# The scan's gate product as one matmul of a block-diagonal 128x128 weight

## The chip, the cores and the metric

The kernel runs on one core of a Trainium2 chip. The metric is the device time of one execution in microseconds (us). The profile is of one execution, taken by the hardware profiler; its span reaches from the first to the last instruction.

## The reference, cut to what matters

The reference is one layer of a diffusion backbone over 2048 latent tokens with 256 context tokens ahead of them, 1024 channels, in float32. After a norm and an input projection, two mixers read the tokens: (A) an RWKV-7 recurrence with 8 heads of 64 channels, in two directions, and (B) an RG-LRU recurrence over 512 channels, in two directions. Their outputs are blended, projected, and followed by a mixture of 16 experts. The change concerns the gates of (B):

```
def block_diag_linear(z, w, bias):
    b, t, _ = z.shape
    y = jnp.einsum('bthi,hij->bthj', z.reshape(b, t, LRU_BLOCKS, LRU_BLOCK_DIM), w)
    return y.reshape(b, t, LRU_WIDTH) + bias

def rglru_direction(xb, lp, d, h0):
    xc = causal_dwconv(xb.astype(jnp.float32), lp['conv_w'][d], lp['conv_b'][d])
    rg = jax.nn.sigmoid(block_diag_linear(xc, lp['wa'][d], lp['ba'][d]))
    ig = jax.nn.sigmoid(block_diag_linear(xc, lp['wx'][d], lp['bx'][d]))
    ...
```

There are 8 blocks of 64 channels, so each gate multiplies 64 channels by a 64x64 weight of their own. `a = exp(-8 * rg * softplus(-lam))` is the decay, `sqrt(1 - a*a) * ig * xc` the input, and `h = a * h + input` the recurrence.

## The kernel before, in words

The layer is one program in stages: entry (norm), inward (input projection and the operands of both mixers), scan, blend, outward (projection, router), choice and experts. Every engine has its own queue, written out by hand in the order in which it works; semaphores tie the queues together. `Steps` (L47) numbers the steps of one engine: `did` counts a step, `wait` makes another engine wait for it.

`scan` runs 18 iterations: each takes one of 9 groups of 256 tokens (the first is the context), in both directions, for four of the eight heads of (A), two of them in u = 0 and two in u = 1. `through` (L2382) calls `body` on each engine with two arguments: `a`, the iteration whose triangular systems are built and solved, and `c`, the one before it, whose states are carried through its four chunks. A body on TensorE is: begin0 (products L, Lt), begin1 and begin2 (the two joint products, L2468, u = 0 and 1 together), begin3 (tB, V), begin4 (tK), then five levels of `forward` (F) and `square` (W, T), which are the matmuls of L2453. VectorE evicts the joint products by L2787, four times for each u, and the second joint product waits for those of the first. Between them `states` puts the steps of the chunks, by the table `STATE_AT`: X of chunk 0 after begin0, Z after begin1, S and Y after begin2; X of chunk 1 after begin3, Z after begin4, S and Y after F1; chunk 2 after W1, F2, W2; chunk 3 after F3, W3, F4. All these matmuls are float32, of 64x64 weights, and come in pairs: one on partitions 0 to 63 and one on 64 to 127 (`HALVES`), each on a quarter of the array. Each float32 product is a weight load and a matmul twice over (two passes), so the profile counts twice as many as the code.

Mixer (B) is cut into 72 pieces of 128 channels (two blocks) by 256 tokens, four to an iteration: piece k = 4*it + chunk. ScalarE makes the window and the first tap, VectorE the other three (`taps`), which gives xc, a ring of two tiles [128, 256]. The gate products are part of the chunk's step X on TensorE (L2554): for u = 0 the gate r, for u = 1 the gate i, each into the columns 256 to 511 of bank 0 of that u. Their weights lie in `wbd`, [128, 2, 64]: block 2j on partitions 0 to 63, block 2j+1 on 64 to 127. ScalarE loads them by four DMAs (`load_weights`, L2648) once for each of eight pairs of j and direction, 9 pieces ahead of the next. The step X counts as done by the last gate matmul. ScalarE waits for it and copies X (L2628), later it takes the tanh of both gates (`gates`); the product S waits for that tanh. VectorE copies Z (L2813), updates the state S and works the recurrence of (B) off (`series`, `recur`). SyncE loads the next iteration's operands (L2398 to L2400) when tK's product of this one is done.

Of the kernel before, what the change touches and what calls it, by code (L numbers as in the profile page):

```python
# [14 lines left out]
P = 128  # L15
# [5 lines left out]
HD = 64  # L21
# [3 lines left out]
G = 256  # L25
# [104 lines left out]
HALVES = (slice(0, HD), slice(HD, P))  # L130
# [2151 lines left out]
def scan(nc, t, env):  # L2282
    with ExitStack() as ctx:
        n = Net(nc, ctx, "scan")
# [20 lines left out]
        bank = [[n.ps(f"b{u}{b}", [P, 512]) for b in range(4)] for u in U]  # L2305
# [11 lines left out]
        xc = late[:, first:first + 2 * G].rearrange("p (b c) -> p b c", b=2)  # L2317
        th, sq, la = (late[:, first + k * G:first + (k + 1) * G] for k in range(2, 5))
        large = n.sb("large", [P, G], I32)
        decay, gated, root = (n.sb(x, [P, RING, G]) for x in ("decay", "gated", "root"))  # L2320
        wbd = n.sb("wbd", [P, 2, HD])
        lc = n.sb("lc", [P, 6, 8])
        none = n.sb("none", [P, 4])

# [23 lines left out]
        s_root, s_wbd, s_cols, s_ctx, s_lat, s_z = (n.sem(f"lru_{x}") for x in ("sqrt", "weights", "columns", "context", "latents", "stored"))  # L2348
        s_y = [n.sem(f"y_stored{u}") for u in U]
        s_wp = n.sem("projection_loaded")  # L2350
        s_masks, s_sum, s_zero = n.sem("masks_loaded"), n.sem("mod_summed"), n.sem("state_zero")
# [6 lines left out]
        def blocks(x):  # L2358
            return x[:, :, :].rearrange("p d (c f) -> p (d c) f", f=HD)
# [22 lines left out]
        def through(eng, body):  # L2382
            body((0, 0, 0), None)
            for p in range(NG - 1):
                body((p * 2 + 1, 1, p), (p * 2, 0, p))
                body((p * 2 + 2, 0, p + 1), (p * 2 + 1, 1, p))
            body((LAST, 1, NG - 1), (LAST - 1, 0, NG - 1))
            body(None, (LAST, 1, NG - 1))

        @block.sync  # L2390
        def _(sp):
# [21 lines left out]
            def store(it):  # L2413
                for u in U:
                    ACc[u].wait(sp, "Y3", it)
                    for d in range(2):
                        for h in range(2):
                            dst = env["y"][d, bass.ds(it, 1), :, u * P + h * HD:u * P + (h + 1) * HD].rearrange("o (c s) v -> s (o c) v", s=HD)
                            sp.dma_start(dst, y[u][64 * h:64 * h + 64, 4 * d:4 * d + 4, :]).then_inc(s_y[u], 16)

            n_main = sum(k for _, k in CONST_SIZES)
            load(0, True, True)
            sp.dma_start(masks[:, :], t["consts"][:, n_main:n_main + len(MASKS) * P]).then_inc(s_masks, 16)
# [18 lines left out]
        def _(pe):  # L2442
# [91 lines left out]
            def state(u, c, step, a):  # L2534
                it, b, _ = a
                at = (c, 7 - c)
                every = [(d, h) for d in range(2) for h in HALVES]
                region = lambda to, k, d, h: bank[u][to][h, (2 * k + d) * HD:(2 * k + d + 1) * HD]
                blk = lambda x, d, h: blocks(x[u][b])[h, at[d], :]
                own = lambda x, d, h: aq[u][h, b, d, x * G + at[d] % 4 * HD:x * G + (at[d] % 4 + 1) * HD]  # L2540
                if step == "X":
                    if c:
                        DVc[u].wait(pe, f"Sb{c - 1}", it)
                    else:
                        DV[u].wait(pe, "W5", it)
                        DVc[u].wait(pe, "Sb3", it - 1)
                    for d, h in every:
                        nc.tensor.matmul(region(0, 0, d, h), blk(La, d, h), blk(V, d, h), start=True, stop=False)
                        nc.tensor.matmul(region(0, 0, d, h), own(0, d, h), S[u][h, c % 2, d, :], start=False, stop=True)
                    k = 4 * it + c  # L2550
                    DVt.wait(pe, "t3", k)
                    pe.wait_ge(s_wbd, 64 * (k // NG + 1))
                    for h in HALVES:
                        mm = nc.tensor.matmul(bank[u][0][h, G:2 * G], wbd[h, u, :], xc[h, k % 2, :], start=True, stop=True)  # L2554
                elif step == "Z":
                    ACc[u].wait(pe, f"X{c}", it)
                    for d, h in every:
                        mm = nc.tensor.matmul(region(1, 0, d, h), blk(Wf, d, h), X[u][h, d, :], start=True, stop=True)
                elif step == "S":
                    DVc[u].wait(pe, f"Z{c}", it)  # L2560
                    ACg.wait(pe, "ri"[u], 4 * it + c)
                    for d, h in every:
                        nc.tensor.matmul(region(0, 1, d, h), blk(tK, d, h), blk(V, d, h), start=True, stop=False)
                        mm = nc.tensor.matmul(region(0, 1, d, h), blk(tB, d, h), Z[u][h, d, :], start=False, stop=True)
                else:
                    for d, h in every:
                        nc.tensor.matmul(region(1, 1, d, h), blk(Lk, d, h), blk(V, d, h), start=True, stop=False)
                        nc.tensor.matmul(region(1, 1, d, h), own(1, d, h), S[u][h, c % 2, d, :], start=False, stop=False)
                        mm = nc.tensor.matmul(region(1, 1, d, h), blk(Lb, d, h), Z[u][h, d, :], start=False, stop=True)
                PEc[u].did(f"{step}{c}", mm)  # L2570

            def states(at, c):
                if c is not None and at in STATE_AT:
                    chunk, step = STATE_AT[at]
                    for part in ("SY" if step == "S" else step):
                        for u in U:
                            state(u, chunk, part, c)
# [19 lines left out]
            for u in U:  # L2597
                PE[u].start(pe)
                PEc[u].start(pe)
            pe.wait_ge(s_zero, 3)  # L2600
            through(pe, body)

        @block.scalar
        def _(act):
# [32 lines left out]
            def load_raw(j, part):  # L2637
                src = env["xb"][j * P:(j + 1) * P]
                if part == "context":
                    act.dma_start(raw[:, 0:CTX], src[:, 1:1 + CTX]).then_inc(s_ctx, 16)  # L2640
                else:
                    act.dma_start(raw[:, CTX:], src[:, LAT0:LAT0 + SEQ]).then_inc(s_lat, 16)

            def load_weights(g):
                j, d = g // 2, g % 2
                for m, name in enumerate(("lru_wa", "lru_wx")):
                    for h in range(2):
                        act.dma_start(wbd[64 * h:64 * h + 64, m, :], t[name][0, d, 2 * j + h]).then_inc(s_wbd, 16)  # L2648

            def window(k):  # L2650
                if k > LAST_PIECE:
# [33 lines left out]
            def gates(k):  # L2685
                j, d, m, i = lru_of(k)
                if k:
                    ACq.wait(act, "root", k - 1)
                else:
                    act.wait_ge(s_cols, 6)  # L2690
                ACg.did("r", act.activation(th[:, :], bank[0][0][:, G:2 * G], ACT.Tanh, scale=0.5, bias=lru_col(4, j, d)))
                if k >= RING:
                    DVs.wait(act, "scan", k - RING)
                ACg.did("i", act.activation(gated[:, k % RING, :], bank[1][0][:, G:2 * G], ACT.Tanh, scale=0.5, bias=lru_col(5, j, d)))
                if k % NG == NG - 1 and k < LAST_PIECE:
                    load_weights(k // NG + 1)
# [65 lines left out]
                s.start(act)  # L2762
            load_raw(0, "context")
            load_raw(0, "latents")
            act.wait_ge(s_zero, 3)
            load_weights(0)
            through(act, body)
            roots(LAST)
# [4 lines left out]
        def _(dve):  # L2773
# [130 lines left out]
                    states(f"W{m}", c)  # L2904

            dve.memset(none[:, :], 0.0).then_inc(s_zero, 1)
            for x, (src, by, plus) in enumerate(((sp8[:, 0, :], 0.5, 0.0), (sp8[:, 1, :], 0.5, 0.0), (sp8[:, 1, :], 1.0 / 12, 0.0), (sp8[:, 1, :], 1.0 / 12, -0.5),
                                                 (cols[:, COL["lru_ba"]:COL["lru_ba"] + 8], 0.5, 0.0), (cols[:, COL["lru_bx"]:COL["lru_bx"] + 8], 0.5, 0.0))):
                dve.tensor_scalar(lc[:, x, :], src, by, plus, ALU.mult, ALU.add).then_inc(s_cols, 1)
            for s in (DVt, DVi, DVq, DVs):  # L2910
                s.start(dve)
            for u in U:
                DV[u].start(dve)
                DVc[u].start(dve)
                dve.memset(S[u][:, 0, :, :], 0.0).then_inc(s_zero, 1)
            dve.wait_ge(s_zero, 3)
            dve.wait_ge(s_masks, 16)
            through(dve, body)
            series(LAST_PIECE)
# [83 lines left out]
def backbone_layer(nc, t, out, scratch):  # L3003
    with ExitStack() as ctx:
# [28 lines left out]
        with ExitStack() as inner:  # L3033
            m = Net(nc, inner, "rest")
            env["modsum"] = m.sb("modsum", [P, 4 * D])[:, :]
            with ExitStack() as ahead:
                m = Net(nc, ahead, "proj")
                m.sb("space", [P, KD, D])
                env["wp"], env["wp_lo"] = m.sb_both("lo", [P, KD, D])
            scan(nc, t, env)  # L3040
            with ExitStack() as inner2:
                m = Net(nc, inner2, "wo")
                env["wo"], env["wo_lo"] = m.sb_both("lo", [P, KD, D])
                blend(nc, t, env)
                outward(nc, t, env)
# [32 lines left out]
```

## Time and profile before

| | us |
|---|---|
| three runs | 4198.46, 4190.9, 4198.44 |
| median | 4198.44 |
| profiled execution, span | 4190.6 |
| scan's steady part, 1195 to 2390 of the span | 1195 |

The page gives the profiled execution by its span alone; the shortest of the three runs is 0.3 us above it.

| engine, whole span | busy us | share |
|---|---|---|
| TensorE matmuls | 3609.0 | 86% |
| TensorE weight loads | 3216.5 | 77% |
| VectorE | 2427.7 | 58% |
| ScalarE | 1876.2 | 45% |
| GpSimd | 1273.3 | 30% |

Busy time is that in which at least one instruction of the engine runs; matmuls overlap, so their durations add up to more. A wait or an idle time is named by what ended it; "issue" means that nothing that the profile shows ended it. The mean granted clock of TensorE over the span is 0.939.

### The profile page before, as it was taken

The page shows a single profiled execution, that of the slowest core. Times are in us where ns is not written, and L with a number is a line of the kernel's source. Part 1 is how long each engine was busy: PE and PEld are TensorE (multiplying, and loading weights), DVE is VectorE, ACT ScalarE, POOL GpSimd, SP SyncE. Part 2 cuts the span into 40 slices and gives each one's busy share as a digit, 9 for nine tenths or more (in the row PEclk, how much of TensorE's full clock was granted, in tenths as well). Part 3 has the DMA queues.
Part 4 walks back from the last instruction along what each step waited for, and adds up shares of the span by engine and source line. Part 5 has one row for each costly group of instructions (what it writes and reads, how often), then busy time and mean ns, then how long its engine had stood idle before and what let it go on. Part 6 is the DMA issues. An engine that isn't in the chain of part 4 may idle for free. (4 is left out here: it accounts for less than half of the span.)

```text
span 4190.6 us, 114323 instructions
## 1 busy us (share of the span) xinstructions
PE 3609.0 (86%) x50045; PEld 3216.5 (77%) x50045; DVE 2427.7 (58%) x4367; ACT 1876.2 (45%) x3279; POOL 1273.3 (30%) x1258
## 2 busy tenths in 40 slices
PE   5699999999777777777777678799399999999997
PEld 2578888888677777777777678777299999999987
DVE  3236676630047666767676765433567676666666
ACT  3246665631145554555454544233244344434454
POOL 1223333321056464556554245300101111010202
PEclk8899999999889999999999889899599999999999
DMA  5235555532333333333332267443366667676786
GB/s 171 68 120 177 188 175 170 170 130 72 112 76 92 84 84 80 86 100 86 84 93 66 63 194 224 138 141 115 102 197 206 206 206 216 194 216 200 230 288 226
DMA packets 565269, 612.66 MB, mean 146 GB/s; under 512 B 66018, under 2 KB 469284, under 8 KB 563748
## 3 DMA queue, kind: packets, MB, share of 16 engines
q1 hardware_dynamic: 515620, 493.82, 38.1%
q0 software_dynamic: 22688, 80.75, 6.5%
q10 hardware_dynamic: 26464, 30.77, 2.4%
q8 instruction: 395, 6.47, 0.7%
q14 instruction: 102, 0.84, 0.1%
HBM read 443.62 MB, written 161.50 MB: 144 GB/s over the span
## 5 line engine op out<-in xcount | busy, mean ns | idle before, releaser
L578 PE MATMUL moe_h<-moe_xt_hi,moe_w_hi 128*128 128x256 f32 x2048 | 582.6, 284 | 7.3 <-DVE moe_w_lo L430 3.4
L430 DVE TENSOR_TENSOR moe_w_lo<-moe_w_lo_whole,moe_w_hi 128x2048 fp32r<-128x2048 f32 x254 | 446.3, 1757 | 242.3 <-ACT moe_w_hi L646 195.5
L578 PE MATMUL moe_h<-moe_xt_lo,moe_w_hi 128*128 128x256 f32 x2048 | 580.3, 283 | 0.0
L578 PE MATMUL moe_h<-moe_xt_hi,moe_w_lo 128*128 128x256 f32 x2048 | 580.2, 283 | 0.0
L1963 PE MATMUL inward_pp<-u_u_hi,inward_w_hi 128*128 128x512 f32 (+1 forms) x1360 | 527.6, 388 | 20.6 <-POOL inward_w_lo L2123 20.6
L1963 PE MATMUL inward_pp<-u_u_lo,inward_w_hi 128*128 128x512 f32 (+1 forms) x1360 | 516.0, 379 | 0.0
L1963 PE MATMUL inward_pp<-u_u_hi,inward_w_lo 128*128 128x512 f32 (+1 forms) x1360 | 515.6, 379 | 0.0
L578 PEld LDWEIGHTS moe_h<-moe_xt_hi,moe_w_hi 128*128 128x128 f32 x2048 | 393.4, 192 | 18.3 <-issue 5.8
L578 PEld LDWEIGHTS moe_h<-moe_xt_lo,moe_w_hi 128*128 128x128 f32 x2048 | 393.5, 192 | 3.6
L578 PEld LDWEIGHTS moe_h<-moe_xt_hi,moe_w_lo 128*128 128x128 f32 x2048 | 393.4, 192 | 0.0
L486 POOL DMA_INDIRECT scratch_x<-moe_ys,moe_who x30 | 86.1, 2869 | 863.7 <-DVE moe_ys L752 746.7
L1963 PEld LDWEIGHTS inward_pp<-u_u_hi,inward_w_hi 128*128 128x128 f32 x1360 | 257.2, 189 | 79.8 <-POOL inward_w_lo L2123 20.8
L1963 PEld LDWEIGHTS inward_pp<-u_u_hi,inward_w_lo 128*128 128x128 f32 x1360 | 257.3, 189 | 48.8
L1963 PEld LDWEIGHTS inward_pp<-u_u_lo,inward_w_hi 128*128 128x128 f32 x1360 | 257.5, 189 | 46.5
L2453 PE MATMUL scan_b<-scan_F,scan_T 64*64 64x64 f32 x5760 | 220.3, 230 | 56.5 <-issue 50.4
L2453 PE MATMUL scan_b<-scan_W,scan_H 64*64 64x64 f32 x5760 | 213.7, 228 | 52.0 <-issue 36.3
L2087 ACT ACTIVATE inward_out<-inward_pp 128x512 f32<-128x512 f32 (+1 forms) x170 | 97.6, 578 | 358.9 <-PE inward_pp L1963 358.0
L2453 PEld LDWEIGHTS scan_b<-scan_F,scan_T 64*64 64x64 f32 x5760 | 198.7, 142 | 71.5 <-issue 63.9
L2453 PEld LDWEIGHTS scan_b<-scan_W,scan_H 64*64 64x64 f32 x5760 | 195.5, 143 | 65.8 <-issue 65.4
L628 ACT ACTIVATE moe_w_hi<-moe_w_lo_whole 128x2048 fp32r<-128x2048 f32 x127 | 241.4, 1901 | 7.8 <-DMA moe_w_lo_whole<-in_moe_w 5.6
L2964 POOL TENSOR_TENSOR scan_H<-scan_L,scan_masks 128x512 f32<-128x512 f32 x180 | 238.3, 1353 | 5.5 <-PE scan_b L2453 5.5
L646 ACT ACTIVATE moe_w_hi<-moe_w_lo_whole 128x1024 fp32r<-128x1024 f32 x127 | 134.5, 1059 | 227.8 <-PE moe_y L553 227.6
(397 smaller groups left out, 9893.0 us busy)
## 6 DMA issues: line engine op xcount, KB each, us to landing
moe_w_lo_whole<-in_moe_w SPq DMA_DIRECT2D x384, 512.0 KB, 5.1
scratch_ops<-inward_ops SPq DMA_DIRECT2D x72, 514.0 KB, 3.8
scan_over<-scratch_ops SPq DMA_DIRECT2D x72, 512.0 KB, 10.1
inward_w_lo_whole<-in_w_in SPq DMA_DIRECT2D x38, 512.0 KB, 4.5
scan_aq<-scratch_ops SPq DMA_DIRECT2D x36, 516.0 KB, 5.3
scratch_gates<-inward_out SPq DMA_DIRECT2D x64, 256.0 KB, 2.1
all_late<-in_w_mod POOLq DMA_DIRECT2D x32, 512.0 KB, 4.4
rest_modsum<-scratch_gates SPq DMA_DIRECT2D x64, 256.0 KB, 3.4
```

Source lines behind the costliest of these rows:

```text
L430: return nc.vector.tensor_tensor(x_lo, x, x_hi.bitcast(F32), ALU.subtract)
L486: pool.indirect_dma_start(rows, bass.IndirectOffsetOnAxis(w_[h][:, :], 0), ys[:, u, h, :], None, compute_op=ALU.add).then_inc(s_sc, 16)
L578: mm = nc.tensor.matmul(hb[ft % 2][m][:, 0:CAP], w_, x_, start=(k == 0 and part == 0), stop=(k == KD - 1 and part == 2))
L628: AC.did(f"{u}w13h{ft}", act.activation(w13_hi[:, to], w13[:, at], ACT.Copy))
L646: AC.did(f"{u}w2h{ft}", act.activation(w2_hi[:, to], w2[:, at], ACT.Copy))
L1963: mm = nc.tensor.matmul(pp[k % NB][:, 0:size], wx, ux, start=(kk_ == 0 and part == 0), stop=(kk_ == KD - 1 and part == 2))
L2087: act.activation(out[:, k % R, 0:size], pp[k % NB][:, 0:size], func).then_inc(s_ev, 1)
L2453: mm = nc.tensor.matmul(bank[u][to][other if across else h, k * HD:(k + 1) * HD], lhs(h, k), rhs(h, k), start=True, stop=True)
L2964: PO[u].did(f"H{m}", pool.tensor_tensor(four(H[u][(m - 1) % 3][:, :, :]), four(L[u][:, :, :]), masked(f"lev{m}t"), ALU.mult))
```

## The change

The weight tile becomes [128, 2, 128] and is set to zero once, at the scan's start, by VectorE; the DMAs write block 2j into the upper left quarter and block 2j+1 into the lower right one. The two matmuls on halves become one of the whole array, over all 128 partitions of xc. The zeroing is a fourth count of the semaphore `s_zero`, for which TensorE, ScalarE (ahead of its first weight load) and VectorE wait at the start.

```
-        wbd = n.sb("wbd", [P, 2, HD])
+        wbd = n.sb("wbd", [P, 2, P])
...
-                    for h in HALVES:
-                        mm = nc.tensor.matmul(bank[u][0][h, G:2 * G], wbd[h, u, :], xc[h, k % 2, :], start=True, stop=True)
+                    mm = nc.tensor.matmul(bank[u][0][:, G:2 * G], wbd[:, u, :], xc[:, k % 2, :], start=True, stop=True)
...
-            pe.wait_ge(s_zero, 3)
+            pe.wait_ge(s_zero, 4)
...
-                        act.dma_start(wbd[64 * h:64 * h + 64, m, :], t[name][0, d, 2 * j + h]).then_inc(s_wbd, 16)
+                        act.dma_start(wbd[64 * h:64 * h + 64, m, 64 * h:64 * h + 64], t[name][0, d, 2 * j + h]).then_inc(s_wbd, 16)
...
-            act.wait_ge(s_zero, 3)
+            act.wait_ge(s_zero, 4)
...
             dve.memset(none[:, :], 0.0).then_inc(s_zero, 1)
+            dve.memset(wbd[:, :, :], 0.0).then_inc(s_zero, 1)
...
-            dve.wait_ge(s_zero, 3)
+            dve.wait_ge(s_zero, 4)
```

## Rows read from the trace of the kernel before

**Rows 1.** Busy time by engine, scan's steady part; then granted clock, DMA share, GB/s.
```profile
1195.00:2390.00 1195.00, 915.71 (x32460) 870.26 (x32455) 815.39 (x1730) 644.74 (x1575) 624.09 (x634) 0.92 0.32 83
```
**Rows 2.** Waits in 1195 to 2390: who <- for whom, us in total, times, longest.
```profile
DVE scan_T L2800 <- PE scan_b L2453: 148.5, 73, 8.0
ACT scan_X L2628 <- PE scan_b L2554: 147.8, 92, 9.6
...
PE scan_b L2453 <- issue: 139.6, 99, 6.6
PE scan_b L2468 <- issue: 41.4, 18, 2.7
PE scan_b L2563 <- DVE scan_Z L2813: 30.1, 16, 3.3
```
**Rows 3.** The gate's instructions (median of 576), and one gate on TensorE's timeline.
```profile
L2554 PE MATMUL scan_b<-all_late,scan_wbd x576: 376/378/677, 1195.7 to 2386.9; 64*64 64x256 f32 x192
...
1612.13 0.65 PE L2554 MATMUL scan_b<-all_late,scan_wbd 64*64 64x256 f32 x4
1612.57 0.33 PE L2548 MATMUL scan_b<-scan_V,scan_La 64*64 64x64 f32 x4
```
**Rows 4.** TensorE's timeline in the blend: eight float32 passes, then the faster form.
```profile
2469.77 1.89 PE L1124 MATMUL blend_pg<-blend_sg,blend_g 128*128 128x256 f32 x8
...
2471.61 0.28 PE L1141 MATMUL blend_pm<-blend_z_lo,blend_w_hi 128*128 128x256 f32 x1
2471.73 0.28 PE L1141 MATMUL blend_pm<-blend_z_hi,proj_lo 128*128 128x256 f32 x1
```
**Rows 5.** TensorE's timeline in the inward stage, around a step of 64x128 weights.
```profile
614.49 0.39 PE L1963 MATMUL inward_pp<-u_u_lo,inward_w_hi 128*128 128x512 f32 x1
614.72 0.39 PE L1963 MATMUL inward_pp<-u_u_hi,inward_w_lo 128*128 128x512 f32 x1
615.04 0.48 PE L1937 MATMUL inward_pzw<-inward_low,inward_wst 64*128 64x256 f32 x1
...
615.36 0.38 PE L1937 MATMUL inward_pzw<-inward_low,inward_wst 64*128 64x256 f32 x1
...
615.57 0.38 PE L1937 MATMUL inward_pzw<-inward_low,inward_wst 64*128 64x256 f32 x1
...
615.80 0.38 PE L1937 MATMUL inward_pza<-inward_low,inward_wst 64*128 64x256 f32 x1
...
616.44 0.40 PE L1963 MATMUL inward_pp<-u_u_lo,inward_w_hi 128*128 128x512 f32 x1
```
**Rows 6.** TensorE's timeline in the outward stage, into a step of 128x16 weights.
```profile
2748.33 0.40 PE L1458 MATMUL outward_po<-outward_w_hi,outward_m_lo 128*128 128x512 f32 x1
2748.65 0.39 PE L1477 MATMUL outward_pl<-outward_xt,outward_ruler 128*16 128x256 f32 x1
```
**Rows 7.** TensorE's timeline in the scan, the first 64x64 matmul after a pause.
```profile
1614.18 0.27 PE L2548 MATMUL scan_b<-scan_V,scan_La 64*64 64x64 f32 x1 [1.17 <-issue]
```
**Rows 8.** TensorE's timeline at the lower clock, out of a 64x128 step.
```profile
256.37 0.63 PE L1937 MATMUL inward_pza<-inward_low,inward_wst 64*128 64x256 f32 x1
...
257.52 0.63 PE L1963 MATMUL inward_pp<-u_u_lo,inward_w_hi 128*128 128x512 f32 x1
```
**Rows 9.** Timelines of VectorE and TensorE between the two joint products.
```profile
1616.86 0.76 DVE L2787 TENSOR_TENSOR scan_W<-scan_b,scan_masks 128x256 f32<-128x256 f32 x2 [2.53 <-PE scan_b L2468]
...
1619.70 0.33 PE L2468 MATMUL scan_b<-scan_aq,scan_ob 64*64 64x128 f32 x2 [2.42 <-issue]
```
**Rows 10.** Timelines of SyncE's queue and TensorE, the next operands' transfers and after.
```profile
1630.36 0.56 SPq L2398 DMA_DIRECT2D scan_ob<-scratch_ops  x1
...
1645.43 0.38 PE L2548 MATMUL scan_b<-scan_V,scan_La 64*64 64x64 f32 x2 [6.24 <-issue]
```
**Rows 11.** Timelines of VectorE and TensorE at the start of the scan.
```profile
1118.64 0.39 DVE L2915 MEMSET scan_S<- 128x128 f32 x2 [0.29 <-issue]
...
1126.18 1.98 PE L2453 MATMUL scan_b<-scan_ob,scan_aq 64*64 64x64 f32 x64 [12.34 <-DMA scan_ob<-scratch_ops]
```

## The prediction

> **What bounds the kernel now.** I read the share of each engine in the scan first, because the edit lies there alone [rows 1]. In those 1195 us TensorE is busy for 916, VectorE for 815, ScalarE for 645, GpSimd for 624, and the granted clock is 0.92: 16% of the time at the lower level (1.2 GHz), the rest at 2.4 GHz. TensorE is the busiest, yet it has 279 us without a matmul, so the question is who ends its idle time, and who waits for it. The waits [rows 2] answer the second part: VectorE waits for TensorE's products (148.5 us for T alone), ScalarE waits 147.8 us for the very instruction that is changed, L2554, since the state's X is reported by the gate product's last matmul. TensorE's own waits are of three kinds. 18 times, once an iteration, it waits 2.4 us ahead of L2468: the second joint product follows VectorE's eight evictions of the first, which start when the first is done. 16 times it waits for VectorE's Z (30.1 us). And 139.6 us are "issue" in the middle of L2453's steps, with no semaphore between the instructions. So the scan is a loop through TensorE, VectorE and ScalarE in which TensorE is either working or waiting for what follows from its own last product. A delay on TensorE counts unless one of those pauses swallows it.
>
> **The change part by part.** Work of the gate product before: four matmuls of 64x64 weights and 256 columns (two halves, each float32 product in two passes) at 378 ns each, both halves at once [rows 3]. The timeline shows it: the four passes fill 1612.13 to 1612.78, the next step's first matmul starts at 1612.57, that is 0.44 us after the first pass, and no gap stands at either end. So a gate costs 0.44 us of TensorE's stream. There are 576 such passes, hence 576/4 = 144 gates, two in each of 18x4 chunks.
>
> After: one 128x128 weight and 256 columns, two passes. A float32 product of just that size stands in the blend: eight passes in 1.89 us, the last of which takes 0.38, so (1.89-0.38)/7 = 0.216 us a pass, with the 128-wide weight loads hidden [rows 4]. Two passes: 0.43 us. The stream is as long as before, since the halves ran at once already. Nothing is won there.
>
> What is added is a change of the array's tile shape, 64x64 to 128x128 and back, 144 times. The trace has no such pair, but it has three neighbours of it. Between a 128x128 step and a 64x128 step of 256 columns in float32 [rows 5]: from the last 128x128 matmul (614.72) to the second pass of the other shape (615.36) go 0.64 us; without a switch it would be one 512-column interval, 614.49 to 614.72 = 0.23, and one pass, 615.36 to 615.57 = 0.21. The switch costs 0.20 us. Back again, 615.80 to 616.44 = 0.64 against 0.21+0.23: 0.20 us. It is no matter of the data type: in [rows 4] float32 passes are followed by the faster form within one shape; the last pass starts at 2469.77+1.89-0.38 = 2471.28, plus its 0.22 and one short interval (2471.61 to 2471.73 = 0.12) that makes 2471.62, and the second short matmul starts at 2471.61. Nothing is lost. Into 128x16 [rows 6]: the last wide matmul ends at 2748.73, the first narrow one at 2749.04, 0.31 us later, where one pass of 0.21 should lie between two ends: 0.10 us. So a switch is some 0.10 us for emptying the array, and on top the first weight load, which nothing covers: the first matmul takes 0.48 instead of 0.38 with 128 columns of weights, 0.39 instead of 0.38 with 16. With 64 columns, the first matmul after any pause takes 0.27 against 0.22 in the stream [rows 7], so 0.05. Entering the gate: 0.10+0.10 = 0.20. Leaving it: 0.10+0.05 = 0.15. Together 0.35 us a gate. The bounds: 0.20 if two switches cost what one into the narrow weight costs, 0.40 if both cost what the wide one does.
>
> The Trainium skill bears on this (TensorEngine Tiling (Array Packing), section Key Properties): a change of the tiling mode, as against another tile of the same mode, drains TensorE. [...]
>
> At the lower clock the way back costs more [rows 8]: 256.37 to 257.52 is 1.15, against 0.43 for a pass (twice 0.216) and 0.43 to 0.45 for the 512 columns (twice 0.216, or twice 0.23), so about 1.15-0.86 = 0.29, 1.45 times 0.20. With 16% of the gates there: 144 x 0.35 x (1+0.16x0.45) = 50.4 x 1.07 = 54 us.
>
> How much of it reaches the end? Eight gates fall in an iteration, two ahead of each of the first joint product, of tK's product (begin4), of F2 and of W3. Chunk 0's pair (0.7 us) delays the first joint product; VectorE started its evictions 0.2 us after that was done, after an idle time of its own of 2.53 us, and TensorE waited 2.42 us for them [rows 9]. Nothing there absorbs; all of it counts. Chunk 1's pair falls before the wait for VectorE's Z, 30.1/16 = 1.9 us [rows 2], which VectorE copies late, behind its recurrence. That wait would swallow it. But the pair also delays tK, at whose end SyncE starts the six transfers for the next operands (1630.36), and in their shadow TensorE stands still for 6.24 us in the middle of a step, until 1645.43 [rows 10]: I read this as its instructions arriving late behind that data, a pause of the "issue" kind that comes once in nearly every iteration and whose end is tied to the transfers. So the pair is swallowed once and comes back through the transfers; I count two thirds. Chunks 2 and 3 stand in the dense part, where pauses are short: nine tenths. Mean (1+0.67+0.9+0.9)/4 = 0.87.
>
> 54 x 0.87 = 47 us.
>
> The rest is small. 288 matmuls and 288 weight loads fewer (half of 576 each) cost nothing where the array is the limit. The memset of 128x256 elements on VectorE comes once, ahead of two of 128x128 that take 0.39 together, so about 0.4 us, and it holds the scan's start only if the operands are there: TensorE's first matmul waits 12.34 us for a transfer until 1126.18, so 0 [rows 11]. The weights' transfers write 64 columns of a longer row: the same packets, long before they are needed. TensorE, ScalarE and VectorE wait for a fourth count of a semaphore that is there some 0.4 us later than the third now, under the same cover: 0. Within the scan ScalarE gets X 0.20 us later, and what it then has queued (X's copy, the decays, the gates' tanh) is needed by Z's product, which stands behind the first joint product, tK's, F2's or W3's matmuls: covered, by 0.8 us or more.
>
> The profiled execution has a span of 4190.6 us; of the three runs the shortest, 4190.9, is 0.3 above it, and the median, 4198.44, 7.8. I put the sum on the median: 4198.4 + 47 = 4245 us.
>
> **The rivals.**
> Swallowed. The pauses of TensorE (279 us in all, 139.6 of them "issue") are not tied to its progress but to deliveries of instructions or to VectorE, and each 0.35 us lets these catch up. For it: there is 5 times as much idle time as is added. Against it: the pause ahead of L2468 follows from TensorE's own product, and VectorE's idle time ends nearly always with TensorE. If chunk 1's pair vanishes wholly and half of the others', 54 x (0.5x0.75) = 20 us: 4218 us.
>
> Dearer. With 64x64 tiles two streams must end and two must start, and the loads for the next four quarters, now made ahead, come all at once. If the switches cost 0.25 each, at both clocks in the same ratio, 144 x 0.5 x 1.07 = 77 us: 4275 us. For it: no row shows this pair. Against: the 64x128 step of [rows 5] runs as two streams as well, one on each half of the rows.
>
> Not slower. The one mechanism is that 64x64 and 128x128 need no emptying between them when the wide weight can be loaded in the background. Then the 576 instructions fewer are all that is left. They are 0.85% of the scan's some 68,000 matmuls and weight loads, and where instructions come late (139.6 us say that they do) that is up to 0.0085 x 1195 = 10 us: 4188 us. It decides once a gate's two switches cost less than 0.07 us together (10/144). Against: every switch of shape in [rows 5, 6, 8] costs 0.10 or more.
>
> That the change does not do what it says can't be: the weight's other two quarters are zero, the instruction is one.
>
> **Chances.** Forecast 0.70 (4230 to 4262), swallowed 0.14, dearer 0.09, not slower 0.07. A measurement of this kernel tells about 0.2%, 8 us, from no change. Of the last case 0.03 is faster by more than that and 0.04 within it; all others are slower: 0.93. The range of 4217 to 4268 takes in the swallowed case's value, all of the forecast, and half of the way to the dearer one.
>
> **What would show it.** The gate's line should have 288 matmuls of 128*128, 128x256, the first pass about 0.48 us and the second 0.38. On the timeline of one gate, the first pass starts 0.07 us before the last 64x64 matmul's end (now it starts 0.004 after the start of it), and the next step's first matmul takes 0.27 us. From a gate's first pass to the second matmul of the next step should be 0.35 us more than now. TensorE's weight loads should get new "issue" idle time at L2554 and at the lines behind it, L2548, L2468, L2453. The wait ahead of the second joint product stays 2.4 us (all passed on); that for VectorE's Z shrinks by up to 0.7 us an iteration. The scan's 1195 us should be near 1242, and everything behind it unchanged. An unchanged start of the matmul behind the gate would prove me wrong on the switch; switches as sized with an iteration of the same 66 us would prove me wrong on the way to the end.

## The result: slower by 28 us, and the profile after

The changed kernel takes 4220.68 us (median of 4) against 4195.53 us for the kernel before, run beside it: +25 us, ratio 1.0070, 95% interval 1.0054 to 1.0087, which is +23 to +36 us. A second series gave 1.0063 (1.0047 to 1.0078). Results are given from here on as the ratio's distance from 1, times 4190 us: that is +29 and +26 us, and I take +28 us, their mean. The direction is the forecast one; the size is little more than half of the 47 us forecast.

The scan's part of both executions by windows, each up to the scan's last matmul (columns: length; busy time of TensorE, its weight loads, VectorE, ScalarE, GpSimd with their instruction counts; granted clock; DMA share; GB/s). Before, for a window 4 us longer than that of [rows 1]:

```profile
1195.00:2394.00 1199.00, 919.18 (x32525) 873.74 (x32522) 818.22 (x1739) 646.74 (x1579) 625.34 (x636) 0.92 0.32 83
```

After:

```profile
1195.00:2422.00 1227.00, 974.61 (x32200) 880.68 (x32200) 809.41 (x1738) 650.48 (x1579) 627.26 (x635) 0.92 0.32 81
```

The scan is 28 us longer, where 47 were forecast; the rest of the execution is longer by 0.9 us. TensorE is busy 55 us more (a matmul that starts before the last one has ended and then waits for its weights counts as busy, so most of the switches is in this number), and idle 27 us less (279.8 to 252.4). So what was put on TensorE is more than the 54 us that I had summed, and half of the 55 went into time in which it stood still before. The chain that ended last is unchanged: 26% TensorE, in the experts.

One gate on TensorE's timeline after the change; it answers to [rows 3, 7]:

```profile
1619.01 0.22 PE L2549 MATMUL scan_b<-scan_S,scan_aq 64*64 64x64 f32 x1
1619.03 0.33 PE L2548 MATMUL scan_b<-scan_V,scan_La 64*64 64x64 f32 x4
1619.15 0.33 PE L2549 MATMUL scan_b<-scan_S,scan_aq 64*64 64x64 f32 x4
1619.41 0.70 PE L2553 MATMUL scan_b<-all_late,scan_wbd 128*128 128x256 f32 x2
...
1619.73 0.38 PE L2553 MATMUL scan_b<-all_late,scan_wbd 128*128 128x256 f32 x1
1620.04 0.27 PE L2548 MATMUL scan_b<-scan_V,scan_La 64*64 64x64 f32 x1
```

The last 64x64 group ends at 1619.48; the gate starts 0.07 us ahead of that, its first pass takes 0.48 us (the median below), the second starts at 1619.73 and takes 0.38, and the next step's first matmul starts 0.31 us after the second pass did and takes 0.27. All the gate's instructions:

```profile
L2553 PEld LDWEIGHTS scan_b<-all_late,scan_wbd x288: 186/189/333, 1194.2 to 2415.5; 128*128 128x128 f32 x144
L2553 PE MATMUL scan_b<-all_late,scan_wbd x288: 379/483/793, 1194.2 to 2415.7; 128*128 128x256 f32 x144
```

TensorE's and ScalarE's waits after, which answer to [rows 2]:

```profile
PE scan_b L2453 <- issue: 126.5, 85, 6.4
PE scan_b L2468 <- issue: 41.2, 17, 2.4
PE scan_b L2548 <- issue: 30.9, 8, 6.6
PE scan_b L2562 <- DVE scan_Z L2812: 19.0, 15, 2.1
...
ACT scan_X L2627 <- PE scan_b L2553: 205.0, 117, 10.2
```

The wait ahead of the second joint product is what it was, 2.4 us each. That for Z fell from 32.5 us (the same window before) to 19.0. ScalarE waits 57 us more for the gate.

### The profile page after: what moved, and what is told of

Read it like the earlier page. It is cut to its first block and busy times, and to the rows that moved or that the text cites. A ratio compares the mean times of both kernels' runs of the same rounds, so it can differ in the third digit from the quotient of the medians.

```text
span 4219.5 us, 113748 instructions
## 1 busy us (share of the span) xinstructions
PE 3668.7 (87%) x49757; PEld 3227.6 (76%) x49757; DVE 2417.1 (57%) x4368; ACT 1880.4 (45%) x3279; POOL 1279.3 (30%) x1258
## 5 line engine op out<-in xcount | busy, mean ns | idle before, releaser
L2453 PE MATMUL scan_b<-scan_F,scan_T 64*64 64x64 f32 x5760 | 213.1, 228 | 55.0 <-issue 54.1
L2453 PE MATMUL scan_b<-scan_W,scan_H 64*64 64x64 f32 x5760 | 214.8, 230 | 45.6 <-issue 33.2
L2453 PEld LDWEIGHTS scan_b<-scan_W,scan_H 64*64 64x64 f32 x5760 | 197.8, 145 | 65.3 <-issue 64.5
L2453 PEld LDWEIGHTS scan_b<-scan_F,scan_T 64*64 64x64 f32 x5760 | 194.7, 141 | 58.9 <-issue 57.6
```

Source lines behind the costliest of these rows:

```text
L2453: mm = nc.tensor.matmul(bank[u][to][other if across else h, k * HD:(k + 1) * HD], lhs(h, k), rhs(h, k), start=True, stop=True)
```

## The experiments

All ran on the same chip type beside the kernel before, five rounds each. All use the changed kernel's weight tile unless said otherwise; a gate "on quarters" then takes the tile's two diagonal quarters.

**The layout alone.**

```
-                    mm = nc.tensor.matmul(bank[u][0][:, G:2 * G], wbd[:, u, :], xc[:, k % 2, :], start=True, stop=True)
+                    for h in HALVES:
+                        mm = nc.tensor.matmul(bank[u][0][h, G:2 * G], wbd[h, u, h], xc[h, k % 2, :], start=True, stop=True)
```

> The changed kernel (128-wide weight tile, its memset, its transfers, the fourth count) with the gate product back on two 64x64 quarters of that tile. Theory (the switch of the tile shape is the whole cost): the time of the kernel before, within 4 us; matmul starts around the gate as before. Rival (the layout, the memset or the moved addresses cost something): up to +5 to +25 us, the size of the change itself.

Measured: 1.0003 (0.9991 to 1.0015), +1 us. The tile, the memset, the transfers and the fourth count cost nothing that shows (the interval is -4 to +6 us), as forecast. The cost is the matmul's shape, and this run is the base for the traces below.

**Two chunks of four.**

```
-                    mm = nc.tensor.matmul(bank[u][0][:, G:2 * G], wbd[:, u, :], xc[:, k % 2, :], start=True, stop=True)
+                    if c in (0, 1):
+                        mm = nc.tensor.matmul(bank[u][0][:, G:2 * G], wbd[:, u, :], xc[:, k % 2, :], start=True, stop=True)
+                    else:
+                        for h in HALVES:
+                            mm = nc.tensor.matmul(bank[u][0][h, G:2 * G], wbd[h, u, h], xc[h, k % 2, :], start=True, stop=True)
```

> The whole-array product in chunks 0 and 1 only, quarters in chunks 2 and 3. Each of the 72 whole products puts 0.35 us on TensorE's queue, 25 us in sum. Theory A (what the traces of before and after show when put side by side: both early pairs are made up for by the wait for Z and by W1): 0 to +6 us. Theory B (every pause absorbs about half, wherever the pair stands): +12 to +14 us. My prediction's shares (1 and 0.67): +22 us.

Measured: 1.0032 (1.0021 to 1.0044), +13 us. The early pairs are not free: theory A misses here, and so do my shares (+22); theory B holds.

With `c in (2, 3)` in place of `c in (0, 1)`:

> The whole-array product in chunks 2 and 3 only. Theory A (the late pairs pass on, chunk 2's at 1.5 times the cost since it often stands behind the long pause, at the lower clock): +20 to +27 us, nearly all of the change's cost. Theory B (half of each, wherever): +12 to +14 us. My prediction's shares (0.9 and 0.9): +25 us.

Measured: 1.0061 (1.0048 to 1.0075), +26 us. Theory B misses here. The two halves add to 39 us, more than the whole change's 28: the intervals (9 to 18, 20 to 31, 20 to 36) let them meet, but barely. The shares that I had given (1 and 0.67; 0.9 and 0.9) give the time of the late pairs alone, and that by the luck of two errors, as shown below.

**Twice the switches, the same columns.**

```
-                    mm = nc.tensor.matmul(bank[u][0][:, G:2 * G], wbd[:, u, :], xc[:, k % 2, :], start=True, stop=True)
+                    mm = nc.tensor.matmul(bank[u][0][:, G + 0:G + 96], wbd[:, u, :], xc[:, k % 2, 0:96], start=True, stop=True)
+                    for h in HALVES:
+                        mm = nc.tensor.matmul(bank[u][0][h, G + 96:G + 160], wbd[h, u, h], xc[h, k % 2, 96:160], start=True, stop=True)
+                    mm = nc.tensor.matmul(bank[u][0][:, G + 160:G + 256], wbd[:, u, :], xc[:, k % 2, 160:256], start=True, stop=True)
```

> Each gate in three pieces of columns, 96 whole-array, 64 on quarters, 96 whole-array: the same columns, twice the switches, so 0.70 us a gate and some 108 us in sum over the scan, against 54. Theory A (a fixed slack takes up the early pairs, 0.7 to 1.5 us an iteration, and is used up): the second dose passes on nearly whole, +65 to +80 us. Theory B (a constant share of about half): +50 to +55 us.

Measured: 1.0192 (1.0175 to 1.0208), +80 us, the upper end of theory A. The first dose of switches cost 28 us, the second 52. Windows of the scan, the layout alone:

```profile
1195.00:2393.00 1198.00, 916.38 (x32543) 868.43 (x32539) 817.26 (x1741) 647.12 (x1581) 625.06 (x636) 0.93 0.32 83
```

The changed kernel, second series:

```profile
1195.00:2417.00 1222.00, 977.93 (x32252) 885.30 (x32251) 808.38 (x1739) 650.17 (x1580) 627.17 (x635) 0.92 0.31 81
```

Twice the switches:

```profile
1195.00:2470.00 1275.00, 1043.17 (x33113) 965.72 (x33108) 797.60 (x1726) 645.48 (x1568) 626.82 (x636) 0.90 0.31 78
```

From the first to the second, busy time grows by 61.5 us, idle time (length less busy) falls from 281.6 to 244.1, by 37.5: 61% of the dose is absorbed. From the second to the third busy time grows by 65.2 and idle time falls by 12.3, to 231.8: 19%. So the doses are not absorbed by a constant share, and TensorE's idle time has given way by some 50 us in all. That the rest of it can't is not shown: the second dose also brings 864 matmuls and 864 weight loads more, and if 576 instructions more cost up to 8 us (the run with the gate in two pieces, below), these could make up to 24 of its 52 us.

**The changed kernel again, and its instruction count.**

> The changed kernel itself again, beside the others of this call, to narrow its interval: +29 us was measured (+23 to +36), of some 54 us put on TensorE's queue. If what the traces of the earlier runs show is additive (the wait for Z swallows 13 to 16 us of it, nothing else does), it should be +38; the sum of the two half changes (chunks 0 and 1: +13, chunks 2 and 3: +26) says +39. If the pauses in the middle of steps take up some more, +25 to +32.

Measured: 1.0063 (1.0047 to 1.0078), +26 us. The wait for Z alone does not account for what was swallowed.

```
-                    mm = nc.tensor.matmul(bank[u][0][:, G:2 * G], wbd[:, u, :], xc[:, k % 2, :], start=True, stop=True)
+                    mm = nc.tensor.matmul(bank[u][0][:, G + 0:G + 128], wbd[:, u, :], xc[:, k % 2, 0:128], start=True, stop=True)
+                    mm = nc.tensor.matmul(bank[u][0][:, G + 128:G + 256], wbd[:, u, :], xc[:, k % 2, 128:256], start=True, stop=True)
```

> The whole-array gate in two pieces of 128 columns: the same columns and the same two switches, but as many matmuls and weight loads as the kernel before had (four of each a gate instead of two). Theory A (the switches alone make the change's cost, the number of instructions gives nothing back): the changed kernel's time within 4 us, about +29. Theory B (the 576 instructions fewer gave back up to 10 us, since TensorE's instructions arrive late): 8 to 10 us slower than the changed kernel of the same call, so +37 or more.

Measured: 1.0082 (1.0068 to 1.0096), +34 us, 8 us above the changed kernel of the same series, whose interval it meets. In its trace a gate is 0.013 us longer, 2 us in all. The rest may be the instructions or chance; the run does not settle it.

**Without the transfers' burst.** Both kernels (quarters, whole array) with the edit below: it leaves out most of the operands' transfers from the second iteration on, and every iteration works on those of the first.

```
-                src = env["ops"][:, it]
+                src = env["ops"][:, 0]
...
-                        sp.dma_start(ob[u][:, :, :], src[u][:, :, 4 * G + 4:OPS]).then_inc(s_ob[u], 16)
-                        sp.dma_start(over[u][0:HD, :, :], src[u][HD:P, :, 0:4 * G]).then_inc(s_over0[u], 16)
-                        sp.dma_start(over[u][HD:P, :, :], src[u][0:HD, :, 0:4 * G]).then_inc(s_over1[u], 16)
+                        n1, n4 = (G, 4 * G) if it == 0 else (16, 16)
+                        sp.dma_start(ob[u][:, :, 0:n1], src[u][:, :, 4 * G + 4:4 * G + 4 + n1]).then_inc(s_ob[u], 16)
+                        sp.dma_start(over[u][0:HD, :, 0:n4], src[u][HD:P, :, 0:n4]).then_inc(s_over0[u], 16)
+                        sp.dma_start(over[u][HD:P, :, 0:n4], src[u][0:HD, :, 0:n4]).then_inc(s_over1[u], 16)
```

> Gates on quarters, and the six operand transfers of an iteration (2.5 MB, SyncE L2398 to L2400) cut to 16 columns each from the second iteration on, all operands being those of the first. Theory A (TensorE's pause of some 5 us an iteration in the middle of W1 to F2 comes from instructions queued behind those transfers): the pause goes, 17 x 4.8 = 80 us, so about -80 us. Theory B (the pause has another cause, such as the order of the program): 0 to -10 us and the pause stays.

Measured: 0.9770 (0.9757 to 0.9783), -96 us, so theory B falls. The long pause of [rows 10] is gone from the trace: the longest "issue" wait of the line that is L2453 in the other kernels is 3.6 us, where the layout alone has 5.5 there and 6.6 at L2548. Of the 93 us by which the scan is shorter, 63 are idle time and 30 busy time, at a granted clock of 0.95 in place of 0.93. That these pauses are late instructions is seen in the kernel before by the DMA queues' packets (queue, kind: packets, MB, share of 16 engines). Queue q8 is TensorE's: it has 395 packets for 100,090 matmuls and weight loads, 393 in the changed kernel with 576 fewer, 400 in the run with twice the switches, with 1728 more than that. First 1622 to 1634, then 1635 to 1642.5, inside the burst, then 1642.5 to 1647:

```profile
q1 hardware_dynamic: 352, 0.59, 18.1%
...
q8 instruction: 3, 0.05, 1.7%
...
q1 hardware_dynamic: 658, 1.68, 103.9%
...
q8 instruction: 2, 0.03, 3.8%
```

Within the burst all 16 engines are full, and the view of 1635 to 1642.5 has no packet of the instruction queue; TensorE runs dry at 1639.2 and goes on at 1645.43, after the packet that starts at 1642.8 and takes 1.4 us.

> The same cut of the transfers with the whole-array gates. To be read against the run with quarters and the cut. Theory A, as in my prediction (chunk 1's pair is swallowed by the wait for Z and comes back through the transfers that tK's end starts): without the transfers it no longer comes back, so the difference is 54 less 16 = 38 us or less. Theory B (the late instructions absorb part of the switches, since TensorE asks for them later): without that pause the difference grows from 29 to 45 us or more. If neither the pause nor the transfers matter for the switches: 29 us.

Measured: 0.9796 (0.9777 to 0.9815), -85 us, so the whole-array gates cost +11 us (+1 to +20) here. Theory B falls clearly; theory A had the direction, with a figure that was too high. The windows, quarters first:

```profile
1195.00:2300.00 1105.00, 886.38 (x32375) 841.82 (x32377) 820.31 (x1733) 641.24 (x1568) 623.72 (x634) 0.95 0.19 52
```

whole array:

```profile
1195.00:2300.00 1105.00, 931.30 (x32089) 847.73 (x32091) 815.93 (x1734) 646.27 (x1569) 625.51 (x634) 0.96 0.19 52
```

The two profiled executions are equally long: 44.9 us more busy, 44.9 us less idle. That of the whole-array gates is one of the faster ones of its kernel; by all executions 11 us do reach the end.

**Is it the wait for Z?** Both kernels with VectorE's recurrence of the second mixer cut to 32 of 256 columns; most of that mixer's output is left out. (The edit also sets `z` to zero at the start, with one more count of `s_zero`.)

```
-                DVs.did("in", dve.scalar_tensor_tensor(out=x, in0=gated[:, k % RING, :], scalar=0.5, in1=x, op0=ALU.mult, op1=ALU.mult))
+                DVs.did("in", dve.scalar_tensor_tensor(out=x[:, 0:32], in0=gated[:, k % RING, 0:32], scalar=0.5, in1=x[:, 0:32], op0=ALU.mult, op1=ALU.mult))
...
-                way = slice(None) if d == 0 else slice(None, None, -1)
+                way = slice(0, 32)
...
-                piece = z.rearrange("p (r w) -> p w r", w=GRID_W)[:, 8 * i:8 * i + 8, :]
-                h = x.rearrange("p (w r) -> p w r", r=GRID_H)
+                piece = z[:, 256 * i:256 * i + 32]
+                h = x[:, 0:32]
```

> Gates on quarters, and VectorE's recurrence of the second mixer (input, scan and sum of each piece) cut from 256 to 32 columns, so it leaves most of that output out. VectorE then copies Z of chunk 1 in time. Both theories: TensorE's wait for Z (30 us over the scan) goes nearly whole; the time falls by up to that, less what comes back in the pauses behind it: -10 to -30 us.

Measured: 0.9977 (0.9968 to 0.9986), -10 us, the low end. Its waits of TensorE:

```profile
PE scan_b L2453 <- issue: 161.7, 105, 7.0
PE scan_b L2468 <- issue: 39.0, 17, 2.7
```

No wait for Z is among the seven longest, of which the last has 4.5 us. But L2453's "issue" time rose from 138.5 (layout alone) to 161.7 us. TensorE reaches the burst earlier, and stands there longer.

> The same cut recurrence with whole-array gates, to be read against the run with quarters. Theory A (the wait for Z, late by VectorE's recurrence, is what swallowed 12 us of the change's cost): with the wait gone the difference grows from +26 to about +38 us. Theory B (the wait only moved; what falls due behind it sets the time anyway): the difference stays at +26, within 8.

Measured: 1.0027 (1.0014 to 1.0039), +11 us, so the whole-array gates cost 21 us (+14 to +28) here. Theory A falls. The wait for Z is not what makes the change cheaper; where it is removed, the switches are absorbed all the same.

**The transfers in two groups.** The kernel before, nothing left out:

```
-            def load(it, own, rest):
+            def load(it, own, rest, us=U):
                 src = env["ops"][:, it]
-                for u in U:
+                for u in us:
...
-                for u in U:
-                    PE[u].wait(sp, "tK", it)
-                load(it + 1, False, True)
+                for u, step in ((0, "tK"), (1, "W2")):
+                    PE[u].wait(sp, step, it)
+                    load(it + 1, False, True, (u,))
```

> The kernel before, with the next operands' six transfers in two groups: u = 0 when tK is done, as now, and u = 1 only when W of level 2 is done, some 20 us later. Nothing is left out. If TensorE's long pause (4.8 us an iteration, 82 us in all) is due to instructions queued behind one burst of 2.5 MB that lasts some 14 us, and its buffered instructions carry it some 9 us, two bursts of 7 us should be bridged: -60 to -90 us against the kernel before. If any transfer of 1.25 MB delays it alike, two pauses of 2 to 3 us: 0 to -20 us.

Measured: 0.9977 (0.9968 to 0.9986), -10 us: faster than both kernels, 4176.66 us. The second theory was right: each burst of 1.25 MB makes its own pause. SyncE's queue shows the two groups, the second 19 us later:

```profile
1627.37 0.56 SPq L2398 DMA_DIRECT2D scan_ob<-scratch_ops  x1
...
1646.38 0.53 SPq L2398 DMA_DIRECT2D scan_ob<-scratch_ops  x1
```

> The changed kernel (whole-array gates) with the same two groups of transfers, to be read against the run with quarters and two groups. Theory A (without the long pause, the shorter pauses and the wait for Z take up most of the switches, and chunk 2's gates no longer stand in the lower clock behind it): +11 us, as with the cut transfers, within 8. Theory B (the cut transfers had hidden it in another way): +26 us as in the plain pair.

Measured: 1.0033 (1.0018 to 1.0048), +14 us, so the whole-array gates cost 23 us (+16 to +31) with two groups, as theory B has it. So the bursts set the 11 us of the pair without transfers apart. Whether by the pauses alone or by the lower clock behind them is open: a gate's two passes start 0.32 us apart at the higher clock and 0.59 us at the lower, and by that 27 and 24 of the 144 gates ran at the lower clock in the two executions of the changed kernel, 18 in this run (8 of them in chunk 2) and 3 without the transfers. A gate and its step take 0.7 us longer there (1.77 against 1.06), so the 15 gates between the last two make up to 10 of the 12 us by which 23 and 11 differ; on quarters 7 and 2 gates ran there.

**Where idle time gave way.** All of the scan's matmuls are in the traces (33,984, or 33,696 with whole-array gates). I took them in the order of their starts, counted them off by the program's steps, and summed, by the step that followed, the time in which none ran (us):

| before the step | layout alone | changed, 2nd series | no burst, quarters | no burst, whole |
|---|---|---|---|---|
| X of chunk 0, first joint, Z | 12.3 | 6.7 | 9.4 | 6.3 |
| second joint | 44.2 | 44.2 | 44.3 | 44.1 |
| chunk 0's S to Z of chunk 1, F1 | 18.8 | 12.9 | 18.6 | 15.5 |
| S of chunk 1 (the wait for Z) | 30.1 | 18.2 | 30.3 | 18.8 |
| then up to F2 | 88.0 | 84.3 | 8.5 | 7.9 |
| Z2, W2, to F3 | 21.4 | 16.8 | 31.1 | 18.6 |
| chunk 3, F4 | 23.7 | 10.3 | 25.7 | 11.8 |
| W4, F5, W5, begin0 | 72.8 | 80.9 | 77.8 | 78.5 |
| sum | 311.2 | 274.3 | 245.6 | 201.5 |

From the first column to the second, the pause ahead of the second joint product gives nothing, the wait for Z 12 us, and the short pauses around the gates of chunks 0, 2 and 3 (rows 1, 6 and 7) together 24 us. Some 5.5 us of the first row are one wait of the first iteration, in either kernel. In chunk 3 these are mainly "issue" pauses of under 1.5 us in the middle of steps (15.3 to 4.7 us). Around chunk 2 they are not: there the "issue" pauses stay (13.6 and 13.5), and the waits for ScalarE's copy of F shrink, from 6.5 to 2.1 us. The last row grows by 8 us.

## Why the prediction was right in direction and too high

**Right: the switch.** In 17 iterations, from the start of X's last matmul to the end of the second matmul behind the gate is 0.71 us with quarters and 1.058 with the whole array for u = 0, chunks 0, 1 and 3: +0.348 us, against 0.35 forecast. To the end of the whole next step it is +0.39. The parts are as I had put them together from [rows 5 to 7]: first pass 0.48, second 0.38, the next one's first matmul 0.27. The Trainium skill's rule (TensorEngine Tiling (Array Packing), section Key Properties) that a change of the tiling mode drains TensorE holds for 64x64 to 128x128 too, at that price. The stream itself won nothing, and the layout cost nothing.

**Missed, first: the sum of what is put on TensorE.** I had 54 us. Where the gates stand it is more than the growth of the busy time as a whole (55 to 62 us) tells: from X's last matmul of u = 0 to the end of the step behind u = 1's gate, TensorE is busy 281.7 us in 17 iterations against 206.8 before, +75 us (+62 without the bursts, at the higher clock). In the rest of the scan it is busy 12 to 18 us less; why its matmuls stand closer there is not shown.

The step of the prediction that was wrong is that one gate stands for all 144: I had read the gap of 0.44 us from one gate with u = 0. For u = 1 the step behind the gate is the first joint product, tK, F2 or W3. The products of tK and F2 use only the two quarters off the diagonal. With quarters they ran beside the gate's passes. Before, the gate of chunk 1 and tK:

```profile
1768.40 0.43 PE L2554 MATMUL scan_b<-all_late,scan_wbd 64*64 64x256 f32 x2
1768.41 0.44 PE L2453 MATMUL scan_b<-all_consts,scan_over 64*64 64x64 f32 x7
1768.64 0.38 PE L2554 MATMUL scan_b<-all_late,scan_wbd 64*64 64x256 f32 x1
```

tK's first matmul starts 0.01 us after the gate's first pass. After:

```profile
1780.13 0.70 PE L2553 MATMUL scan_b<-all_late,scan_wbd 128*128 128x256 f32 x2
1780.76 0.45 PE L2453 MATMUL scan_b<-all_consts,scan_over 64*64 64x64 f32 x8
```

0.63 us. From X's last matmul to the end of the whole step behind the gate, u = 1 went from 2.10 (layout alone; 2.17 before) to 2.86 us in chunk 1 (tK), and without the bursts from 1.10 to 1.93 in chunk 2 (F2): +0.7 to +0.8, not +0.35. The joint product and W3 have products on all four quarters; there it is +0.36 (2.40 to 2.76) and +0.42 (1.52 to 1.94).

The lower clock had the right price where no overlap is lost. At the lower clock, after:

```profile
1299.17 1.22 PE L2553 MATMUL scan_b<-all_late,scan_wbd 128*128 128x256 f32 x2
1300.32 0.58 PE L2453 MATMUL scan_b<-scan_W,scan_H 64*64 64x64 f32 x5
```

A gate of chunk 2 and its step, u = 0, took 1.77 us there against 1.27: +0.50, where 1.45 times 0.35 is 0.51. I had spread the lower clock evenly over the gates, while 26 of the 27 that ran at it stand in chunk 2, behind the long pause; but 27 of 144 is 19%, near the 16% forecast. What the lower clock adds beyond that is in chunk 2, where the overlap with F2 is lost at the lower clock too: 12 of the 13 us by which the sum at the gates is larger with the bursts (75 to 62).

**Missed, second, and by more: how much reaches the end.** The step that failed is "Mean (1+0.67+0.9+0.9)/4 = 0.87". Measured: 24 of 61.5 us between two profiled executions (0.4), 28 of 55 between the other two (0.5), and by the sum at the gates 28 of 75. By the same sum chunks 0 and 1 put 35 us on TensorE, of which 13 arrive, and chunks 2 and 3 put 44, of which 26 arrive. I had called the dense part's pauses short and so without weight. They are short, but in the table those of chunk 3 alone give 13 us. That is the rival "swallowed", whose 4218 us and whose reason (deliveries that catch up) came nearer than the forecast: without the burst the two profiled executions are even equally long, with 45 us more busy. Where it and I agree with the runs is the second joint product's wait, which passes everything on. The two errors pull opposite ways, a sum too small and a share too large, so the total came out nearer to the measured time than either factor did, by luck. The stated range holds the measured time only because its lower end was drawn to take in that rival's value; the forecast's own 4230 to 4262 does not.

**Half right: the comeback through the transfers.** Chunk 1's pair delays tK and with it the burst. With bursts the change costs 21 to 28 us, also with two of them and also without the wait for Z; without a burst 11 us. So with bursts more of it reaches the end; how much of that is the delayed burst and how much the lower clock behind the pause the runs do not part. The wait for Z and the long pause work as one stretch: the recurrence cut, 30 us vanish from the one and 23 us appear in L2453's "issue" time. How much of the change's cost goes through the burst for each chunk isn't settled either: the long pause falls into other steps from iteration to iteration, and its sum changes by 8 us between two executions of the changed kernel (92.6 and 84.3 us by the table's count). That short pauses gave way because instructions had time to arrive is argued from the long one, for which it is shown; it was not tried by itself, and part of the short pauses were waits for ScalarE.

## What to carry to other kernels

Where halves or quarters of the array work side by side, one product on the whole array saved no time here, cost two changes of shape (0.35 us a round trip) and stopped the overlap with a neighbour on the other quarters (0.7 to 0.8 us in all); where the products around it have the whole array's shape there would be no such change, which no run here tries. Count such a cost at every place where it falls, not at one. What is put on an engine with 23% idle time does not reach the end as a whole: look for how much of the idle time is tied to the engine's own products (44 us here, which gave nothing) and how much to other engines or to deliveries (which gave 37 us). And look at how data bursts stand against the instruction queue: without its bursts of 2.5 MB this kernel was 96 us shorter.

## What the runs showed of the hardware that I had not expected

TensorE's instructions come in by a DMA queue of their own, one packet of 16 KB for about 253 matmuls and weight loads (100,090 to 395 packets). Within a burst that fills all 16 engines nothing of it landed for 7.5 us, and TensorE stood still for 4.8 us an iteration (mean of the layout-alone run's 15 long pauses). Without the bursts the scan was 93 us shorter, 63 of them idle time and 30 busy time at a higher clock. Splitting the burst did not remove the pause but made two: by the table's count 88.0 us up to F2 became some 31, and 9.6 us around chunk 3's X and W3 became 51.5.
